# GpSimd instead of ScalarE casts the mLSTM chunk state to bf16, one step earlier in program order

## The chip, the cores and the metric

The kernel runs on the eight cores of one Trainium2 chip. Every core runs the same program on its own data: one prompt sequence of 2048 tokens and 16 decode sequences of 8 tokens. Nothing is exchanged between cores. The time is the device time in microseconds of the slowest core. The engines of a core are TensorE (PE, matmuls; PEld is its weight load), VectorE (DVE), ScalarE (ACT), GpSimd (POOL) and SyncE (SP, which here only issues DMAs).

## The reference, cut to what matters

One decoder layer: RMS norm, one combined input projection, a pooling branch and an mLSTM branch with four heads of width 256, gates, an output projection and a last RMS norm. The part that the change touches is the recurrence over the chunks of a head:

```python
s = jnp.einsum('bhtd,bhsd->bhts', q, k) * W
num = inter[..., None] * jnp.einsum('bhtd,bhde->bhte', q, C) + jnp.einsum('bhts,bhse->bhte', s, v)
...
C_new = decay[..., None, None] * C + jnp.einsum('bhs,bhsd,bhse->bhde', w_end, k, v)
```

`C` is the state of a head, a 256x256 matrix, and `n` is its normaliser, kept as one more column. The output of a chunk needs the state *before* that chunk.

## The kernel before

**Layout.** The prompt with its 16 meta tokens is cut into 17 chunks: chunk 0 has the 16 meta tokens, chunks 1 to 16 have 128 tokens each. The decode tokens are an 18th chunk, called SC. The state of a head is `C_st[h % 2]`, float32, 128 partitions x 2 x 257. TensorE needs it in bfloat16, in `C_bf[ct % 2]`, two buffers.

**Stages.** After loading, norm, and the pooling branch (to about 245 us in the profiled execution), one loop of `NSTEP` = 71 steps runs. Step s has a head h = s // 17 and a position t = s % 17. Each engine has its own program over the same steps, and the order in these programs is the order in which the engine works. There is no scheduler. The engines are tied by semaphores: `due(name, h, ct)` is a wait for one numbered event, `is_free(use)` a wait until a PSUM bank has been read.

**What TensorE does in step s**, in order: a projection unit named `before` (8 matmuls of 512 columns, L752), V and the transposed K of chunk t (`pe_vk`, L1055 and L1059), the scores of chunk t (`pe_S`, L1089), a unit named `after`, the transposes of chunk t-2's normed output (`pe_H5`, L1309), then for chunk t-1 `pe_NR` (L1174 scores times V, then L1177 q times `C_bf`), `pe_U` (L1186, the state's update) and `pe_T1` (L1240 and L1245, one decode sequence). At t = 9 of heads 0 to 2 `before` and `after` are four short units each, of 128 or 144 columns. From step 56 (head 3, t = 5) the units are halves of the output projection (L1348, 16 matmuls).

**The state's path.** `pe_U` for chunk ct runs in step ct+1, and `dve_U` in the same step adds it to the state (L1197 for ct = 0, L1200 for the others). In step ct+2 ScalarE casts the state to `C_bf` (`act_Cbf`, L1210), and `pe_NR` of chunk ct+1, at the end of that same step, reads it. `dve_U` of chunk ct+1 waits for that cast, since it overwrites the state.

**ScalarE's order in a step**: the evictions of the `before` units (L893 and L895 for the gates o and z, L884 for q and k), the normed output (`act_h4`, L1302, which waits for GpSimd's rstd), V and the scaled K (L1073, L1079), the cast L1210, `act_Csb` (L1232, which casts one decode state `sC` that a DMA brings), and then the evictions of the `after` units.

**GpSimd's order in a step**: a weight load in some steps (L538, L1666, a DMA issue), `pool_seq` for decode sequence t-1 (L1142, L1143), and `pool_rstd` for chunk t-1 (L1285, L1287), which waits for the last of VectorE's statistics (L1278). `dve_U` comes right after these statistics on VectorE. Then, in the output phase, `pool_out`.

**VectorE's order in a step**: the masked scores of chunk t (L1107), `dve_H5` (L1319), the statistics (L1267 to L1278), `dve_U` (L1200), `dve_T2` (L1252), and the gate product of z and o (L921, both operands in SBUF) where a z unit has been evicted. `pe_H5` needs the PSUM bank that L1107 reads.

Of the kernel before, what the change touches and what calls it, by code (L numbers as in the profile page):

```python
# [8 lines left out]
AF = mybir.ActivationFunctionType  # L9
# [54 lines left out]
def out_c0(ct):  # L64
    return TP if ct == SC else 128 * (ct - 1)
# [26 lines left out]
class Tally:  # L92
# [18 lines left out]
    def tick(self, name, *key):  # L111
        h = self.handle(name)
        self.count[name] += 1
        self.at[(name,) + key] = self.count[name]
        return h, 1
# [7 lines left out]
    def due(self, name, *key):  # L123
        h = self.handle(name)
        return h, (self.known[(name,) + key] if self.known is not None else 1)
# [108 lines left out]
def step_of(s):  # L234
    return divmod(s, 17)
# [108 lines left out]
def build_pass(known):  # L344
# [32 lines left out]
    with contextlib.ExitStack() as st:  # L377
        E = st.enter_context
        T = Tally(nc, st, known)
        tick, land, due = T.tick, T.land, T.due  # L380
# [10 lines left out]
        def is_free(use):  # L391
            return T.handle(f"free{bank_of[use]}"), nth_use[use]
# [103 lines left out]
        C_st = [cv.get([128, 2, 257]) for _ in range(2)]  # L496
        C_bf = [cv.get([128, 2, 258], BF16) for _ in range(2)]
# [246 lines left out]
        def pe_claim(pe, use):  # L744

            if use_before[use] is not None:
                pe.wait_ge(*is_free(use_before[use]))
            return bank_of[use]
# [248 lines left out]
        def v_of(h, ct):  # L997
            if ct == SC:
                return va_s[h % 2]
            if h == 3 and ct >= 3:  # L1000
                return v3t[ct - 3]
            return va[(17 * h + ct) % 3]

        def v_ready(eng, h, ct):

            eng.wait_ge(*(is_free(("v3", ct)) if h == 3 and 3 <= ct < SC else due("act_V", h, ct)))
# [4 lines left out]
        def s_of(ct):  # L1011
            return sTm[2 if ct == SC else ct % 2]
# [156 lines left out]
        def pe_NR(pe, h, ct):  # L1169
            c0 = out_c0(ct)  # L1170
            pe_claim(pe, ("NR", h, ct))
            pe.wait_ge(*is_free(("S", h, ct)))
            v_ready(pe, h, ct)
            pe.matmul(out=ps[:, 3, 0:257], lhsT=s_of(ct)[:, :], rhs=v_of(h, ct)[:, 0:257], start=True, stop=False)  # L1174
            pe.wait_ge(*due("act_Cbf", h, ct - 1))
            for dc in range(2):
                ins = pe.matmul(out=ps[:, 3, 0:257], lhsT=qT[:, dc, c0:c0 + 128], rhs=C_bf[(ct - 1) % 2][:, dc, 0:257], start=False, stop=(dc == 1))  # L1177
            ins.then_inc(*tick("pe_NR", h, ct))
# [11 lines left out]
        def dve_U(dve, h, ct):  # L1190
            C = C_st[h % 2]
            dve.wait_ge(*due("pe_U", h, ct))
            if ct == 0:
                if h >= 2:
                    dve.wait_ge(*due(f"Cout{h % 2}", h - 2))
                    dve.wait_ge(*due("pool_nP", h - 2))
                dve.tensor_copy(out=C[:], in_=ps[:, 4:6, 0:257]).then_inc(*freed(("U", h, ct)))  # L1197
            else:
                dve.wait_ge(*due("act_Cbf", h, ct - 1))
                dve.scalar_tensor_tensor(out=C[:], in0=C[:], scalar=dec(h, ct), in1=ps[:, 4:6, 0:257], op0=ALU.mult,  # L1200
                                         op1=ALU.add).then_inc(*freed(("U", h, ct)))

        def act_Cbf(act, h, ct):

            act.wait_ge(*is_free(("U", h, ct)))
            if ct >= 2:
                act.wait_ge(*due("pe_NR", h, ct - 1))
            elif h >= 1:
                act.wait_ge(*due("pe_NR", h - 1, 15 + ct))
            act.activation(out=C_bf[ct % 2][:, :, 0:257], in_=C_st[h % 2][:], func=AF.Copy).then_inc(*tick("act_Cbf", h, ct))  # L1210

        def pool_nP(pool, h):

            pool.wait_ge(*is_free(("U", h, 16)))
            pool.tensor_copy(out=nP[:, 2 * h:2 * h + 2], in_=C_st[h % 2][:, :, 256]).then_inc(*tick("pool_nP", h))
# [241 lines left out]
        def scalar_program(act):  # L1457
            for j in range(6):
                act_tile(act, j)
            for b in BL:  # L1460
                for i, u in enumerate(units_load(b)):
                    act_unit(act, u)
                    j = 6 + 4 * BL.index(b) + i
                    if j < 18:
                        act_tile(act, j)
            act_gates1(act)
            for u in (("sprev", 0), ("sprev", 1), ("utok", 0)):
                act_unit(act, u)
            ks = units_fm("k", 0)
            for u in ks[0:3]:  # L1470
                act_unit(act, u)
            act_gates2(act)
            act_unit(act, ks[3])
            act_unit(act, ks[4])
            act_gates3(act)
            act_nT(act)
            for u in units_pool():
                act_unit(act, u)
            act.wait_ge(*due("pool_ones"))
            act.wait_ge(*due("ppout0", 2))  # L1480
            act.wait_ge(*due("ppout1", 3))
            for s in range(NSTEP):
                h, t = step_of(s)
                before, after = fill_of(s)
                for u in before:
                    act_unit(act, u)
                if s >= 2:
                    h2, t2 = step_of(s - 2)
                    if t2 >= 1 and h2 < 4:
                        act_h4(act, h2, t2)  # L1490
                if s < 68 and t == 0:
                    act_vk(act, h, SC)
                if s < 68:
                    act_vk(act, h, t)
                if s >= 2:
                    h2, t2 = step_of(s - 2)
                    if t2 < 16 and h2 < 4:
                        act_Cbf(act, h2, t2)
                if s < 68 and t >= 1:
                    act_Csb(act, h, t - 1)  # L1500
                for u in after:
                    act_unit(act, u)
                if s >= 2:
                    h2, t2 = step_of(s - 2)
                    if t2 == 16:
                        act_h4(act, h2, SC)
                if s >= 56:
                    act_out(act, s - 56)
                if s == 69:
                    act_nP(act)  # L1510
            for j in range(15, 17):
                act_out(act, j)
# [60 lines left out]
        def gpsimd_program(pool):  # L1573
# [40 lines left out]
            for s in range(NSTEP):  # L1614
                h, t = step_of(s)
# [37 lines left out]
                if s >= 1:  # L1653
                    h1, t1 = step_of(s - 1)
                    if h1 < 4 and t1 >= 1:
                        pool_rstd(pool, h1, t1)
                        if t1 == 16:
                            pool_rstd(pool, h1, SC)
                            pool_nP(pool, h1)
                if s >= 56:  # L1660
                    pool_out(pool, s - 56)
            for j in range(15, 17):
# [125 lines left out]
```

## Time and profile before

| | us |
|---|---|
| median of 3 runs | 721.46 (720.19 to 721.63) |
| the profiled execution | 723.92 |
| its slowest core (7), first to last instruction | 722.4 |
| the other cores | 716.6 to 718.3 |
| busy on core 7: PE / DVE / ACT / POOL | 676.7 / 407.9 / 327.4 / 178.8 |

A row of a timeline gives start, duration, engine, line, operation, output and inputs, count, and in brackets the idle time just before with what ended it. A row of waits gives who waited for whom, the total, how many times, and the longest. Idle time of an engine that does not set the end costs nothing.

### The profile page before, as it was taken

The numbers are of one execution on the slowest core, as the hardware profiler recorded it, in microseconds if no ns is written. First come the engines' busy times: TensorE is split into PE (matmuls) and PEld (weight loads), VectorE is DVE, ScalarE is ACT, GpSimd is POOL, SyncE is SP. The second block draws the span as 40 slices with busy tenths as digits, with TensorE's granted clock in tenths as the row PEclk, the third lists the DMA queues.
The fourth block names the chain that finished last, engine by engine and source line by source line (L and its number), as shares of the span: only waits on it lengthen the run. The fifth ranks groups of instructions, "written<-read, shape, count | busy, mean of one in ns | idle before, by whom it ended". The sixth has DMA issues, their size and how long they took to land.

```text
span 722.4 us, 15895 instructions; the slowest of 8 cores (716.6 to 722.4 us)
## 1 busy us (share of the span) xinstructions
PE 676.7 (94%) x4481; PEld 388.6 (54%) x4481; DVE 407.9 (56%) x933; ACT 327.4 (45%) x694; POOL 178.8 (25%) x405
## 2 busy tenths in 40 slices
PE   1897999999999989999999999998999899999995
PEld 1653454544444546655566666565666655555542
DVE  2862525647355356565566565564664456676652
ACT  2743343333423356555556555565565533343321
POOL 2521000000000223333334232342332323332220
PEclk9998999999999999999999999999999999999998
DMA  8996214105011133343455432464433965667652
GB/s 207 286 248 97 44 29 74 30 15 101 4 32 59 30 73 86 110 129 89 103 127 137 103 104 88 103 147 118 117 90 103 188 197 176 205 195 189 196 180 88
DMA packets 50820, 84.84 MB, mean 117 GB/s; under 512 B 4110, under 2 KB 39058, under 8 KB 50722
## 3 DMA queue, kind: packets, MB, share of 16 engines
q1 hardware_dynamic: 45266, 64.41, 29.1%
q0 software_dynamic: 5472, 19.42, 15.9%
q8 instruction: 42, 0.69, 0.4%
q14 instruction: 40, 0.33, 0.1%
HBM read 75.83 MB, written 27.85 MB: 144 GB/s over the span
## 4 chain that ended last, share of the span: by engine, by line
PE 87%; DMA 5%; DVE 3%; issue 2%; ACT 1%; SPq 0%; POOL 0%; DVEq 0%; POOLq 0%; ACTq 0%
PE ps L752 47%; PE ps L1348 16%; PE ps L1055 7%; DMA yT<-xp 4%; PE ps L1177 2%; PE ps L1186 2%; PE ps L772 2%; PE ps L1240 2%; PE ps L1245 2%; PE ps L1037 1%; DMA reg_a<-sC 1%; PE ps L1309 1%; PE ps L1059 1%; PE ps L1089 1%; PE ps L1174 1%
## 5 line engine op out<-in xcount | busy, mean ns | idle before, releaser
L752 PE MATMUL ps<-xnT,wslot 128*128 128x512 bf16 (+2 forms) x1920 | 384.6, 351 | 5.2 <-ACT reg_t L893 3.3
L752 PEld LDWEIGHTS ps<-xnT,wslot 128*128 128x128 bf16 x1920 | 171.4, 99 | 167.8 <-issue 11.8
L1348 PE MATMUL ps<-wslot,yT 128*128 128x512 bf16 x544 | 121.9, 379 | 0.0
L1285 POOL TENSOR_TENSOR stt<-stt,mhalf 128x1 f32<-128x1 f32 x68 | 38.9, 572 | 279.0 <-DVE stt L1278 279.0
L1319 DVE SCALAR_TENSOR_TENSOR yT<-ps,mh,yT 128x128 bf16<-128x128 bf16 x136 | 41.5, 346 | 77.0 <-PE ps L1309 76.9
L1348 PEld LDWEIGHTS ps<-wslot,yT 128*128 128x128 bf16 x544 | 52.6, 98 | 58.0
L1055 PE MATMUL ps<-wslot,xnT 128*128 128x256 bf16 (+1 forms) x464 | 60.1, 273 | 0.6 <-DVE yT L957 0.4
L1143 POOL TENSOR_SCALAR reg_g<-reg_a,Wf 128x256 bf16<-128x256 bf16 x64 | 59.3, 927 | 0.0
L1055 PEld LDWEIGHTS ps<-wslot,xnT 128*128 128x128 bf16 (+1 forms) x464 | 44.5, 97 | 17.4 <-issue 1.5
L1107 DVE SCALAR_TENSOR_TENSOR reg_a<-ps,EX,cst 128x128 bf16<-128x128 f32 x68 | 23.8, 349 | 53.3 <-PE ps L1089 49.6
L893 ACT ACTIVATE reg_t<-ps 128x512 f32<-128x512 f32 (+1 forms) x40 | 21.3, 532 | 68.7 <-PE ps L752 67.1
L937 DVE TENSOR_TENSOR_SCAN yT<-reg_a 128x2448 f32<-128x2448 f32 x6 | 31.5, 5258 | 34.0 <-ACT reg_a L851 33.7
L538 POOL DMA_DIRECT2D wslot<-wi x28 | 16.1, 578 | 137.8 <-PE ps L784 71.5
L1302 ACT ACTIVATE reg_a<-ps,stt 128x256 bf16<-128x256 f32 x68 | 38.2, 561 | 23.6 <-POOL stt L1287 23.2
L1200 DVE SCALAR_TENSOR_TENSOR reg_a<-reg_a,EX,ps 128x514 f32<-128x514 f32 x64 | 48.0, 750 | 1.3 <-issue 0.4
L1252 DVE SCALAR_TENSOR_TENSOR reg_a<-reg_a,EX,ps 128x512 f32<-128x512 f32 x64 | 47.4, 741 | 0.0
L1369 ACT ACTIVATE junk<-xnT 128x1024 bf16<-128x1024 f32 x17 | 18.0, 1056 | 57.6 <-DVE xnT L1364 57.6
L877 ACT ACTIVATE yT<-ps 128x512 bf16<-128x512 f32 (+1 forms) x40 | 21.1, 532 | 47.0 <-PE ps L752 47.0
L884 ACT ACTIVATE kT<-ps 128x512 bf16<-128x512 f32 (+1 forms) x40 | 21.4, 536 | 45.8 <-PE ps L752 45.6
L1232 ACT ACTIVATE reg_b<-reg_a 128x512 bf16<-128x512 f32 x64 | 40.1, 626 | 2.4 <-DMA reg_a<-sC 2.4
L1210 ACT ACTIVATE reg_a<-reg_a 128x514 bf16<-128x514 f32 x64 | 40.4, 632 | 0.0
L884 ACT ACTIVATE qT<-ps 128x512 bf16<-128x512 f32 (+1 forms) x40 | 21.3, 531 | 42.2 <-PE ps L752 42.2
(167 smaller groups left out, 835.9 us busy)
## 6 DMA issues: line engine op xcount, KB each, us to landing
reg_a<-sC SPq DMA_DIRECT2D x64, 256.0 KB, 3.0
C_sample<-reg_a SPq DMA_DIRECT2D x64, 256.0 KB, 2.2
wslot<-wi POOLq DMA_DIRECT2D x28, 512.0 KB, 6.6
yT<-xp SPq DMA_DIRECT2D x16, 512.0 KB, 11.6
xnT<-xp SPq DMA_DIRECT2D x16, 512.0 KB, 5.3
y_prompt<-xnT SPq DMA_DIRECT2D x16, 512.0 KB, 5.9
wslot<-wo POOLq DMA_DIRECT2D x8, 512.0 KB, 8.7
C_prompt<-reg_a SPq DMA_DIRECT2D x4, 256.0 KB, 3.5
```

What stands on the lines that cost most here:

```text
L752: ins = pe.matmul(out=ps[:, bank, 0:n], lhsT=wt[:, k, f0:f0 + 128], rhs=xnT[:, k, c0:c0 + n], start=(k == 0), stop=(k == 7))
L884: act.activation(out=dst, in_=ps[:, bank, 0:n], func=AF.Copy, scale=1.0 if x == "q" else 1.0 / 16).then_inc(*freed((x, row, b)))
L1055: pe.matmul(out=ps[0:L, bank, 0:256], lhsT=xnT[:, k, c0:c0 + L], rhs=wv[:, k, :], start=(k == 0), stop=(k == 7))
L1143: pool.tensor_scalar(out=kwm[J % 3][:, :], in0=ktok[h % 2][:, :], scalar1=Wf[h % 2][:, j:j + 1], scalar2=None, op0=ALU.mult).then_inc(*tic ...
L1200: dve.scalar_tensor_tensor(out=C[:], in0=C[:], scalar=dec(h, ct), in1=ps[:, 4:6, 0:257], op0=ALU.mult, op1=ALU.add).then_inc(*freed(("U", ...
L1210: act.activation(out=C_bf[ct % 2][:, :, 0:257], in_=C_st[h % 2][:], func=AF.Copy).then_inc(*tick("act_Cbf", h, ct))
L1232: act.activation(out=Csb[J % 2][:], in_=Cf[J % NCF][:], func=AF.Copy).then_inc(*tick("act_Csb", h, j))
L1252: dve.scalar_tensor_tensor(out=Cf[J % NCF][:], in0=Cf[J % NCF][:], scalar=dec_s(h, j), in1=ps[:, 7, :].rearrange("p (d e) -> p d e", e=256 ...
L1285: pool.tensor_tensor(out=s[:, 11:12], in0=s[:, 10:11], in1=mhalf[:, :], op=ALU.pow).then_inc(*tick("pool_pow", i))
L1302: act.activation(out=h_of(ct)[:, :], in_=ps[:, bank_of[use], 0:256], func=AF.Identity, scale=s[:, 11:12], bias=s[:, 12:13]).then_inc(*free ...
L1319: ins = dve.scalar_tensor_tensor(out=yv, in0=ph_of()[:, dc, :], scalar=mh2[:, 2 * h + dc:2 * h + dc + 1], in1=yv, op0=ALU.mult, op1=ALU.mult)
L1348: ins = pe.matmul(out=ps[:, bank, :], lhsT=yT[:, ic, c0:c0 + 128], rhs=wt[:, o0:o0 + 512], start=(ic == 0), stop=(ic == 15))
```

## The change

The cast leaves ScalarE's program, where it stood in step ct+2 behind L1079, and enters GpSimd's, where it stands in step ct+1 behind `pool_rstd`. It is the same data (128 x 514 elements, float32 to bfloat16) and there are as many casts (64). It waits for the same things: the state's update of chunk ct (`is_free(("U", h, ct))`) and the last read of the buffer that it overwrites (`pe_NR` of chunk ct-1). TensorE (L1175) and VectorE (L1199) wait for the new event in place of the old one.

```diff
@@ pe_NR
-            pe.wait_ge(*due("act_Cbf", h, ct - 1))
+            pe.wait_ge(*due("pool_Cbf", h, ct - 1))
@@ dve_U
-                dve.wait_ge(*due("act_Cbf", h, ct - 1))
+                dve.wait_ge(*due("pool_Cbf", h, ct - 1))
@@
-        def act_Cbf(act, h, ct):
-
-            act.wait_ge(*is_free(("U", h, ct)))
+        def pool_Cbf(pool, h, ct):
+
+            pool.wait_ge(*is_free(("U", h, ct)))
             if ct >= 2:
-                act.wait_ge(*due("pe_NR", h, ct - 1))
+                pool.wait_ge(*due("pe_NR", h, ct - 1))
             elif h >= 1:
-                act.wait_ge(*due("pe_NR", h - 1, 15 + ct))
-            act.activation(out=C_bf[ct % 2][:, :, 0:257], in_=C_st[h % 2][:], func=AF.Copy).then_inc(*tick("act_Cbf", h, ct))
+                pool.wait_ge(*due("pe_NR", h - 1, 15 + ct))
+            pool.tensor_copy(out=C_bf[ct % 2][:, :, 0:257], in_=C_st[h % 2][:]).then_inc(*tick("pool_Cbf", h, ct))
@@ scalar_program, behind act_vk(act, h, t)
-                if s >= 2:
-                    h2, t2 = step_of(s - 2)
-                    if t2 < 16 and h2 < 4:
-                        act_Cbf(act, h2, t2)
@@ gpsimd_program, behind pool_rstd and pool_nP
+                    if h1 < 4 and t1 < 16:
+                        pool_Cbf(pool, h1, t1)
```

ScalarE, head 0, step t = 9. Before, from the normed output on:

```order
L1302 ACTIVATE reg_a<-ps,stt2 128x256 [waits pool_h,pe_H5]
L1073 ACTIVATE reg_a<-ps 128x256 [waits pe_vk,pe_U]
L1079 ACTIVATE reg_a<-ps,EX 128x256 [waits pe_U]
L1210 ACTIVATE reg_a<-reg_a 128x2x257 [waits free4,pe_NR]
L1232 ACTIVATE reg_b<-reg_a 128x512 [waits cf0,pe_T1]
L893 ACTIVATE reg_t<-ps 128x128 [waits pe_o,dve_gate_y]
L895 ACTIVATE reg_t<-ps 128x128 [waits pe_z,dve_gate_y]
L884 ACTIVATE kT<-ps 128x144 [waits pe_k] x2
```

The same place now:

```order
L1302 ACTIVATE reg_a<-ps,stt2 128x256 [waits pool_h,pe_H5]
L1073 ACTIVATE reg_a<-ps 128x256 [waits pe_vk,pe_U]
L1079 ACTIVATE reg_a<-ps,EX 128x256 [waits pe_U]
L1232 ACTIVATE reg_b<-reg_a 128x512 [waits cf0,pe_T1]
L893 ACTIVATE reg_t<-ps 128x128 [waits pe_o,dve_gate_y]
L895 ACTIVATE reg_t<-ps 128x128 [waits pe_z,dve_gate_y]
L884 ACTIVATE kT<-ps 128x144 [waits pe_k] x2
```

L1210 has gone, and L1232 and the `after` evictions behind it stand one instruction nearer to L1079.

GpSimd, head 0, steps t = 2 to 4 (`pool_rstd`, a weight load, `pool_seq`). Before:

```order
L1285 TENSOR_TENSOR stt0<-stt0,mhalf 128x1 [waits dve_st]
L1287 TENSOR_SCALAR stt0<-stt0 128x1 [waits pool_pow]
L538 DMA wslot7<-wi 128x2048
L1142 COPY reg_b<-reg_g 128x2x8 [waits pe_T1]
L1143 TENSOR_SCALAR reg_g<-reg_a,Wf0 128x256
L1285 TENSOR_TENSOR stt1<-stt1,mhalf 128x1 [waits dve_st]
L1287 TENSOR_SCALAR stt1<-stt1 128x1 [waits pool_pow]
L1142 COPY reg_b<-reg_g 128x2x8 [waits pe_T1]
```

The same place now:

```order
L1285 TENSOR_TENSOR stt0<-stt0,mhalf 128x1 [waits dve_st]
L1287 TENSOR_SCALAR stt0<-stt0 128x1 [waits pool_pow]
L1210 CAST reg_a<-reg_a 128x2x257 [waits free4]
L538 DMA wslot7<-wi 128x2048
L1142 COPY reg_b<-reg_g 128x2x8 [waits pe_T1]
L1143 TENSOR_SCALAR reg_g<-reg_a,Wf0 128x256
L1285 TENSOR_TENSOR stt1<-stt1,mhalf 128x1 [waits dve_st]
L1287 TENSOR_SCALAR stt1<-stt1 128x1 [waits pool_pow]
L1210 CAST reg_a<-reg_a 128x2x257 [waits free4,pe_NR]
L1142 COPY reg_b<-reg_g 128x2x8 [waits pe_T1]
```

A cast stands behind each L1287, ahead of the next step's weight load and `pool_seq`; `free4` is the state's update, `pe_NR` the buffer's last read.

## Rows read from the trace of the kernel before

**Rows 1.** The page's first line.
```profile
span 722.4 us, 15895 instructions; the slowest of 8 cores (716.6 to 722.4 us)
```
**Rows 2.** Busy time by stretch: length, then PE, PEld, DVE, ACT, POOL, clock, DMA share, GB/s.
```profile
245.00:702.00 457.00, 442.96 (x3044) 267.98 (x3043) 276.26 (x776) 232.73 (x492) 148.56 (x320) 1.00 0.49 134
578.00:702.00 124.00, 124.00 (x694) 64.23 (x693) 81.55 (x190) 45.36 (x85) 35.50 (x83) 1.00 0.63 195
```
**Rows 3.** Waits of TensorE, 245 to 702 us.
```profile
PE ps L752 <- ACT reg_t L893: 3.3, 3, 2.1
PE ps L1309 <- DVE reg_a L1107: 2.8, 4, 0.8
...
PE ps L1177 <- ACT reg_a L1210: 1.6, 2, 1.3
```
**Rows 4.** Waits of GpSimd over the whole span.
```profile
POOL stt L1285 <- DVE stt L1278: 279.0, 68, 11.1
```
**Rows 5.** Timeline of head 0, the first state and its first reader.
```profile
255.14 0.69 DVE L1197 COPY reg_a<-ps 128x514 f32<-128x514 f32 x1 [1.70 <-PE ps L1186]
...
257.85 0.27 PE L1174 MATMUL ps<-reg_a 128*128 128x257 bf16 x1
...
258.63 0.64 ACT L1210 ACTIVATE reg_a<-reg_a 128x514 bf16<-128x514 f32 x1
...
259.41 0.38 PE L1177 MATMUL ps<-reg_a,qT 128*128 128x257 bf16 x2 [1.29 <-ACT reg_a L1210]
```
**Rows 6.** Timeline of head 0, step t = 9.
```profile
298.74 0.64 ACT L1210 ACTIVATE reg_a<-reg_a 128x514 bf16<-128x514 f32 x1
...
299.78 0.28 ACT L893 ACTIVATE reg_t<-ps 128x128 f32<-128x128 f32 x1
...
300.20 1.16 PE L752 MATMUL ps<-xnT,wslot 128*128 128x144 bf16 x16 [0.60 <-ACT reg_t L893]
```
**Rows 7.** Timeline of head 2, steps t = 8 and 9.
```profile
492.53 0.62 POOL L1666 DMA_DIRECT2D wslot<-wo  x1 [0.15 <-issue]
...
492.90 0.42 SPq L1679 DMA_DIRECT2D reg_a<-sC  x1
...
501.98 0.63 ACT L1232 ACTIVATE reg_b<-reg_a 128x512 bf16<-128x512 f32 x1 [1.35 <-DMA reg_a<-sC]
...
502.92 1.16 PE L752 MATMUL ps<-xnT,wslot 128*128 128x144 bf16 x16 [2.06 <-ACT reg_t L893]
```
**Rows 8.** GpSimd's groups by form: count, busy us, mean ns of one, idle before.
```profile
L1143 POOL TENSOR_SCALAR reg_g<-reg_a,Wf 128x256 bf16<-128x256 bf16 x64 | 59.3, 927 | 0.0
...
L1142 POOL COPY reg_b<-reg_g 128x16 bf16<-128x16 bf16 x64 | 12.7, 199 | 2.7 <-ACT reg_a L1075 1.5 <-POOL reg_g L1131 0.9
...
L1131 POOL COPY reg_g<-qT 128x256 bf16<-128x256 bf16 x4 | 1.6, 404 | 0.2 <-POOL reg_b L1611 0.2
```
**Rows 9.** The page's costliest groups: the cast on ScalarE.
```profile
L1210 ACT ACTIVATE reg_a<-reg_a 128x514 bf16<-128x514 f32 x64 | 40.4, 632 | 0.0
```
**Rows 10.** Timeline of head 2, around step t = 8, a step of full length.
```profile
492.12 0.27 POOL L1287 TENSOR_SCALAR stt<-stt 128x1 f32<-128x1 f32 x1 [0.47 <-POOL stt L1285]
...
493.11 0.35 DVE L1107 SCALAR_TENSOR_TENSOR reg_a<-ps,EX,cst 128x128 bf16<-128x128 f32 x1 [0.75 <-PE ps L1089]
...
494.50 0.28 PE L1309 MATMUL ps<-ident,reg_a 128*128 128x128 bf16 x2
...
494.72 0.39 PE L1177 MATMUL ps<-reg_a,qT 128*128 128x257 bf16 x2
...
496.75 0.57 POOL L1285 TENSOR_TENSOR stt<-stt,mhalf 128x1 f32<-128x1 f32 x1 [2.48 <-DVE stt L1278]
```
**Rows 11.** Timeline of head 2, end of step t = 8.
```profile
497.85 0.93 POOL L1143 TENSOR_SCALAR reg_g<-reg_a,Wf 128x256 bf16<-128x256 bf16 x1
497.93 0.93 DVE L921 SCALAR_TENSOR_TENSOR yT<-reg_t 128x512 bf16<-128x512 f32 x1
```
**Rows 12.** Durations of L921, 245 to 722 us: min/median/max ns.
```profile
L921 DVE SCALAR_TENSOR_TENSOR yT<-reg_t x30: 281/693/933, 251.0 to 546.9; 128x512 bf16<-128x512 f32 x24, 128x128 bf16<-128x128 f32 x6
```

## The prediction

> **What bounds the kernel now.** First the busy time by stretch. In the recurrent loop from 245 to 702 us TensorE is busy for 442.96 of 457 us, and in the output phase from 578 to 702 us for all of 124 [rows 2]. ScalarE has 232.73 and GpSimd 148.56 us of work in the same stretch, so neither is the bound, and taking work off ScalarE is worth only what TensorE waits for ScalarE. All that the change could ever give is the 14.0 us in which TensorE is idle there; what lies before 245 us is not touched.
>
> Then TensorE's waits in that stretch [rows 3]. Two of them end on ScalarE and have the cast in or before them: the read of the bf16 state waits for the cast itself, 1.6 us in 2 places, and the short units of t = 9 wait for the eviction L893, 3.3 us in 3 places, one for each of heads 0 to 2. The 2.8 us behind L1107 are VectorE's and stay.
>
> Then GpSimd's waits: it stands still 279.0 us for VectorE's statistics, 68 times, 4.1 us each on average [rows 4]. There is room for a cast in a step, but the room has an edge, worked out below.
>
> The sum is made against the profiled execution: 723.92 us, of which 722.4 is the span of the slowest core [rows 1] and 1.5 lies around it. That is 2.5 us above the median of the runs, 721.46. The sum is subtracted from both alike.
>
> **The change part by part.**
>
> *The cast leaves ScalarE.* 64 x 632 ns = 40.4 us of busy time [rows 9]. Nearly all of it lay beside TensorE's work. On the path were these:
> - The first state. Its update ends at 255.14 + 0.69 = 255.83, but ScalarE comes to the cast only at 258.63, behind the evictions of the next step, and TensorE waits 1.29 us for it [rows 5]. Put one step earlier, the cast can start at about 255.9. TensorE asks for it at 257.85 + 0.27 = 258.12, so any cast under 2.2 us makes the wait vanish: 1.3 us. What is late next there is nothing: V, the scores and the decode operands of that step are done.
> - The second such wait is the rest of the 1.6 us: 0.3 us, by the same reasoning.
> - t = 9 of head 0. ScalarE runs L1210 at 298.74, the decode cast L1232, then L893 at 299.78, and TensorE waits 0.60 us for it [rows 6]. Without L1210 the eviction comes some 0.6 us earlier (0.63, less the overlap of neighbours). 0.6 us back; and the same in head 1, since 3.3 - 2.1 leaves 1.2 for the two: 1.2 us.
> - t = 9 of head 2. Here TensorE waits 2.06 us, but ScalarE itself was held for 1.35 us by the DMA that brings the decode state [rows 7]. If this transfer lands when it did, the cast's removal gives nothing; if it is not late, all 2.1 go. See the next but one paragraph. I take 0.6 us, the part that the other two heads show, with ends of 0 and 2.1.
>
> Sum: 1.3 + 0.3 + 1.2 + 0.6 = 3.4 us, with ends of 2.8 and 4.9.
>
> *The cast comes to GpSimd.* No row shows a float32 to bf16 cast there. From below: the copies, 16 elements in 199 and 256 in 404 ns, are 0.85 ns per element more, so 199 + 498 x 0.854 = 624 ns for 514. From above: L1143, with a scale, takes 927 ns for 256, in proportion 1.86 us for 514 [rows 8]. I take 0.65 us, since the operation is a copy with another type, and keep 0.6 to 1.9. Does it fit? In a full step L1287 ends at 492.12 + 0.27 = 492.39 and VectorE's update, which starts with the statistics' end, is done by then. TensorE reads the state at 494.72 [rows 10]. That leaves 2.33 us, 2.1 with a semaphore's way at both ends. Both 0.65 and 1.9 fit, the latter barely. For GpSimd's own next work: the idle time before the next L1285 is 2.48 us in the row [rows 10], so its rstd is not later either, and `pool_seq`, which now starts a cast later, works a step ahead of its reader. VectorE's update of the next chunk waits for the cast too, but stands even later in the step than the read. Cost: nothing, under cover of GpSimd's idle time; if that cover is gone, each further 0.1 us costs 0.1 us per step. In the output phase the cast also stands ahead of `pool_out`, whose result VectorE needs; TensorE has no wait on VectorE there, and VectorE is busy 81.55 of 124 us [rows 2]. Nothing.
>
> *The weight loads on GpSimd's queue* are issued a cast later, 0.65 to 1.9 us. TensorE waits for none of them now. One matters otherwise: at 492.53 GpSimd issues an output weight load, and 0.4 us later SP issues the decode state load that is then late [rows 7]. With the cast in front, the weight load is issued at about 493.2, behind that transfer instead of ahead of it. That speaks for more than 0.6 us in head 2; against it, the two still share the engines for most of their time. Other loads may fall on decode transfers that are in time now, so I count neither.
>
> *VectorE and GpSimd side by side.* L921 reads two operands from SBUF. Beside L1143 it takes 0.93 us [rows 11] where the median is 0.69 [rows 12]: 0.24 us more. L1143 reads 256 elements and the cast 514, so I estimate 0.24 x 514 / 256 = 0.48 us for a L921 beside the cast. In a full step the update L1200, the decode update and then L921 would end near 492.4 + 0.69 + 0.24 + 0.48 = 493.8, L1107 (0.35) behind it near 494.2, and TensorE needs L1107's bank at 494.50 [rows 10]. Nothing, with 0.3 us to spare.
>
> The Trainium skill (SBUF — State Buffer, Who interferes with whom) states that a VectorE instruction with two SBUF inputs and a GpSimd instruction that reads SBUF block each other fully, for the whole of the one that came first. By that rule L921 at 497.93 would have waited for L1143's end at 498.78 and lasted until 499.47; the row has it end at 498.86, so here the trace does not bear out the full blocking.
>
> **The rivals.**
>
> *Within the noise.* The waits move instead of vanishing: the 1.3 and 0.3 us come back, but at t = 9 the next ring (L1079, or a decode state that now arrives relatively later) takes the 1.8 us, and a shifted weight load costs a us somewhere. 723.9 - 1.6 + 1.0 gives a median of 720.9. For it: head 2 shows that the DMA stands right behind ScalarE's order. Against: heads 0 and 1 show no DMA wait.
>
> *The edge is passed: slower.* If the cast takes longer than 2.1 us, `pe_NR` waits for GpSimd in nearly every step. For a cast of 2.6 us the update-cast-read chain is late by some 0.3 us (in steps without the hold-up of 0.47 us before L1287 in [rows 10] the room is 2.4) in about 45 full steps of heads 0 to 2: 13 us, less the 3.4, a median near 731. For it: GpSimd's L1143 needs 3.6 ns per element, and float32 input has no row. Against: both copies in [rows 8] are far below.
>
> *Full blocking.* If the cast, L1142 and L1143 hold the read side whole and without a gap, L921 would begin only at 492.4 + 0.65 + 0.2 + 0.93 = 494.2, L1107 would end near 495.2, and TensorE would wait 0.7 us at each of the 24 large L921 of [rows 12]: 17 us less 3.4, a median near 735. That is the page's rule at its strongest; the row against it is the one above, so it gets little.
>
> *More than the sum.* Head 2's transfer comes in time (2.1 for 0.6 us): a median of 716.6.
>
> **How the numbers follow.** Likeliest: 3.4 us off, 721.46 - 3.4 = 718.1; with its own ends 716.6 to 718.7, and some tenths of scatter between runs. Chances: forecast with the greater gain 0.74, within the noise 0.17, edge passed 0.06, full blocking 0.03. A measurement of this kernel can tell about 0.2% (1.4 us) from no change. So faster 0.74, same 0.17, slower 0.09. The range for 8 in 10 reaches from 716.2 (the greater gain with the scatter) to 720.9 (the noise case).
>
> **What would show it.** L1210 stands on GpSimd with 64 instructions of about 0.65 us, and ScalarE's busy time is down by 40 us. The waits L1177 behind L1210 are gone. L893's waits fall from 3.3 to 0.6 or less, apart from a late decode transfer. GpSimd's 279 us of waiting fall by about the casts' time. TensorE's idle time from 245 to 702 us, 14.0 us, is about 10.6. Wrong would be: L1177 or L1309 of TensorE waiting for GpSimd or VectorE in many steps, a cast above 2 us, or more waits for decode transfers than the one of now.

## Result and profile after

| | before | after |
|---|---|---|
| median of 15 runs, us | 722.48 (720.19 to 723.99) | 717.87 (715.70 to 720.51) |
| ratio, with 95% interval | | 0.9944 (0.9931 to 0.9958) |
| span of the profiled run's slowest core | 722.4 | 717.1 |
| first to last L1107, median of the cores (range) | 426.2 (425.2 to 428.2) | 420.5 (420.2 to 424.8) |

The ratio is 4.05 us off 722.48; the two medians themselves are 4.6 apart. The last row is a measure that is used throughout below: the time from the first start of L1107 on a core to its last, which covers the recurrent loop and leaves out the start-up; the distance between two neighbouring L1107 is one step's length. By it the loop is 5.7 us shorter in the median of the cores, but on core 6 it is 424.8 us, hardly shorter than before, and the slowest core makes the time.

The page of after, first lines, answers to [rows 1]:

```profile
span 717.1 us, 15822 instructions; the slowest of 8 cores (710.1 to 717.1 us)
...
PE 668.8 (93%) x4408; PEld 389.7 (54%) x4481; DVE 409.4 (57%) x933; ACT 295.2 (41%) x630; POOL 221.3 (31%) x469
```

GpSimd's groups over the span (line, engine, operation, tile, count | busy us, mean ns | idle before and its releasers), against [rows 4, 8]:

```profile
L1210 POOL CAST reg_a<-reg_a 128x514 bf16<-128x514 f32 x64 | 39.9, 623 | 7.4 <-DVE reg_a L1197 6.9 <-issue 0.3 <-DVE reg_a L1200 0.2
L1285 POOL TENSOR_TENSOR stt<-stt,mhalf 128x1 f32<-128x1 f32 x68 | 39.0, 573 | 229.8 <-DVE stt L1278 229.8
L1142 POOL COPY reg_b<-reg_g 128x16 bf16<-128x16 bf16 x64 | 19.4, 303 | 2.6 <-ACT reg_a L1075 1.5 <-POOL reg_g L1131 0.9
```

The 64 casts take 0.62 us each and fill idle time that GpSimd had: its wait for the statistics falls from 279.0 to 229.8 us. The copy behind the cast is 0.1 us longer than before; the last section comes back to it.

TensorE's waits on core 3 of after, one with no late transfer, 240 to 702 us (waits, times, longest), against [rows 3]:

```profile
PE ps L1309 <- DVE reg_a L1107: 2.8, 4, 0.8
PE ps L1151 <- DVE yT L1319: 2.2, 3, 0.8
PE ps L752 <- ACT reg_t L893: 0.5, 1, 0.5
```

No read L1177 waits any more, L893 holds TensorE once (in head 2) instead of three times, and the 2.8 us behind L1107 have stayed. In this stretch TensorE is busy 452.32 of 462 us, so 9.7 us are idle; [rows 2] had 14.0 in 457.

**The first state**, same core, against [rows 5] (start, length, engine, line, with the wait before it):

```profile
248.57 0.69 DVE L1197 COPY reg_a<-ps 128x514 f32<-128x514 f32 x1 [1.70 <-PE ps L1186]
...
249.41 0.61 POOL L1210 CAST reg_a<-reg_a 128x514 bf16<-128x514 f32 x1 [6.89 <-DVE reg_a L1197]
...
251.28 0.27 PE L1174 MATMUL ps<-reg_a 128*128 128x257 bf16 x1
251.39 0.39 PE L1177 MATMUL ps<-reg_a,qT 128*128 128x257 bf16 x2
```

The cast begins 0.15 us behind the update and has been over for 1.3 us when TensorE comes. L1177 starts 0.11 us behind L1174, where it was 1.56. That step goes from 5.77 to 3.99 us.

**Step t = 9 of head 0**, same core, against [rows 6]:

```profile
290.18 0.63 ACT L1232 ACTIVATE reg_b<-reg_a 128x512 bf16<-128x512 f32 x1
...
290.43 1.34 PE L752 MATMUL ps<-xnT,wslot 128*128 128x128 bf16 x16 [0.49 <-ACT reg_a L1079]
290.70 0.28 ACT L893 ACTIVATE reg_t<-ps 128x128 f32<-128x128 f32 x1
...
291.19 0.28 ACT L895 ACTIVATE reg_t<-ps 128x128 f32<-128x128 f32 x1 [0.22 <-PE ps L752]
```

The eviction L893 comes right behind the decode cast L1232 now, and the 0.60 us for which TensorE waited for it are gone from its waits. The 0.49 us behind L1079 are not new. The kernel before has them too, at the same place:

```profile
298.99 0.61 PE L752 MATMUL ps<-xnT,wslot 128*128 128x128 bf16 x8 [0.49 <-ACT reg_a L1079]
```

From this row's start to the start of L1309 behind the short units it took 2.20 us (298.99 to 301.19) and takes 1.68 now (290.43 to 292.11), so 0.52 us came back there; that is what [rows 6] has for one instruction between L1210 and L893 (298.74 to 299.78 for two). The matmuls from L1309 to L1245 and on to the next L752 then take 1.30 us where they took 1.11, so 0.19 is lost again, and the step is 0.33 us shorter (7.22 to 6.89), not 0.6. No run shows where the 0.19 come from.

**Step t = 9 of head 2**, core 6 of after, the slowest, against [rows 7]:

```profile
485.73 0.27 POOL L1287 TENSOR_SCALAR stt<-stt 128x1 f32<-128x1 f32 x1 [0.17 <-DVE reg_a L1200]
485.93 0.62 POOL L1210 CAST reg_a<-reg_a 128x514 bf16<-128x514 f32 x1
...
486.49 0.62 POOL L1664 DMA_DIRECT2D wslot<-wo  x1
...
486.80 0.42 SPq L1677 DMA_DIRECT2D reg_a<-sC  x1
...
488.62 0.39 PE L1177 MATMUL ps<-reg_a,qT 128*128 128x257 bf16 x2
...
495.96 0.63 ACT L1232 ACTIVATE reg_b<-reg_a 128x512 bf16<-128x512 f32 x1 [2.10 <-DMA reg_a<-sC]
...
496.90 0.28 PE L752 MATMUL ps<-xnT,wslot 128*128 128x144 bf16 x2 [2.29 <-ACT reg_t L893]
```

The output weight load is issued 0.31 us ahead of the decode state load, as before (0.37), and the state comes 9 us after its issue. Here that step takes 10.57 us; on the other seven cores 6.98 to 7.42. Before, the eight cores had 7.30 to 10.57, four of them over 8.5.

The 2.29 us of waiting are 1.8 more than the 0.49 that this place has on a core in time, yet the step is 3.6 longer. The rest is TensorE's clock. Behind that wait its granted clock is 0.50, the lower of its two levels (1.2 GHz, not 2.4), for 3.4 us, from 497.2 to 500.6, which costs half of them, 1.7. A row of busy time by stretch, its columns those of [rows 2], and the transposes L1309, which take 0.28 us elsewhere:

```profile
497.30:500.50 3.20, 3.20 (x24) 2.69 (x22) 1.26 (x6) 0.58 (x2) 0.00 (x0) 0.50 0.00 0
```

```profile
498.56 0.42 PE L1309 MATMUL ps<-ident,reg_a 128*128 128x128 bf16 x2
```

In the kernel before the same happened on the two cores with the longest of these steps, core 2 (10.57 us, behind a wait of 2.31) and core 5 (9.91, behind 1.62). It did not on core 7, whose wait was 2.06 and whose step took 8.69.

### The profile page after: what moved, and what is told of

It is laid out like the page before. It is cut to its first block, busy times and chain, and to the rows that moved or that the text cites. A ratio compares the mean times of both kernels' runs of the same rounds, so it can differ in the third digit from the quotient of the medians.

```text
span 717.1 us, 15822 instructions; the slowest of 8 cores (710.1 to 717.1 us)
## 1 busy us (share of the span) xinstructions
PE 668.8 (93%) x4408; PEld 389.7 (54%) x4481; DVE 409.4 (57%) x933; ACT 295.2 (41%) x630; POOL 221.3 (31%) x469
## 4 chain that ended last, share of the span: by engine, by line
PE 83%; DMA 7%; issue 4%; DVE 4%; ACT 1%; SPq 0%; POOL 0%; DVEq 0%; ACTq 0%; POOLq 0%
PE ps L752 44%; PE ps L1348 16%; PE ps L1055 6%; DMA yT<-xp 4%; DMA reg_a<-sC 3%; PE ps L772 2%; PE ps L1186 2%; PE ps L1177 2%; PE ps L1240 2%; PE ps L1245 2%; PE ps L1037 2%; PE ps L1309 1%; PE ps L1089 1%; PE ps L1059 1%; PE ps L1174 1%
## 5 line engine op out<-in xcount | busy, mean ns | idle before, releaser
L752 PE MATMUL ps<-xnT,wslot 128*128 128x512 bf16 (+2 forms) x1863 | 373.7, 349 | 9.7 <-ACT reg_t L893 2.3
L752 PEld LDWEIGHTS ps<-xnT,wslot 128*128 128x128 bf16 x1920 | 171.4, 99 | 166.1 <-issue 9.0
L1348 PE MATMUL ps<-wslot,yT 128*128 128x512 bf16 x529 | 120.3, 379 | 0.7
L1285 POOL TENSOR_TENSOR stt<-stt,mhalf 128x1 f32<-128x1 f32 x68 | 39.0, 573 | 229.8 <-DVE stt L1278 229.8
L1143 POOL TENSOR_SCALAR reg_g<-reg_a,Wf 128x256 bf16<-128x256 bf16 x64 | 59.5, 929 | 0.0
L1107 DVE SCALAR_TENSOR_TENSOR reg_a<-ps,EX,cst 128x128 bf16<-128x128 f32 x68 | 23.8, 350 | 52.6 <-PE ps L1089 49.8
L1200 DVE SCALAR_TENSOR_TENSOR reg_a<-reg_a,EX,ps 128x514 f32<-128x514 f32 x64 | 48.0, 750 | 1.3 <-issue 0.4
L1232 ACT ACTIVATE reg_b<-reg_a 128x512 bf16<-128x512 f32 x64 | 40.2, 628 | 19.5 <-DMA reg_a<-sC 19.5
L893 ACT ACTIVATE reg_t<-ps 128x512 f32<-128x512 f32 (+1 forms) x40 | 21.3, 533 | 63.7 <-PE ps L752 63.6
L1210 POOL CAST reg_a<-reg_a 128x514 bf16<-128x514 f32 x64 | 39.9, 623 | 7.4 <-DVE reg_a L1197 6.9
L921 DVE SCALAR_TENSOR_TENSOR yT<-reg_t 128x512 bf16<-128x512 f32 (+1 forms) x40 | 29.6, 741 | 19.6 <-ACT reg_t L895 19.4
```

The source lines that it names most:

```text
L752: ins = pe.matmul(out=ps[:, bank, 0:n], lhsT=wt[:, k, f0:f0 + 128], rhs=xnT[:, k, c0:c0 + n], start=(k == 0), stop=(k == 7))
L1143: pool.tensor_scalar(out=kwm[J % 3][:, :], in0=ktok[h % 2][:, :], scalar1=Wf[h % 2][:, j:j + 1], scalar2=None, op0=ALU.mult).then_inc(*tic ...
L1210: pool.tensor_copy(out=C_bf[ct % 2][:, :, 0:257], in_=C_st[h % 2][:]).then_inc(*tick("pool_Cbf", h, ct))
L1232: act.activation(out=Csb[J % 2][:], in_=Cf[J % NCF][:], func=AF.Copy).then_inc(*tick("act_Csb", h, j))
L1285: pool.tensor_tensor(out=s[:, 11:12], in0=s[:, 10:11], in1=mhalf[:, :], op=ALU.pow).then_inc(*tick("pool_pow", i))
L1348: ins = pe.matmul(out=ps[:, bank, :], lhsT=yT[:, ic, c0:c0 + 128], rhs=wt[:, o0:o0 + 512], start=(ic == 0), stop=(ic == 15))
```

## Experiments

Loop is the measure above, median of the cores and range; it has less scatter than the time. The ratio is to the kernel before, measured alongside.

**1. The first state's cast alone.** GpSimd casts chunk 0 of each head, ScalarE all others in their old place; TensorE and VectorE wait for whichever engine casts.

```diff
-                    if h1 < 4 and t1 < 16:
+                    if h1 < 4 and t1 < 16 and t1 == 0:
                         pool_Cbf(pool, h1, t1)
@@ scalar_program, behind act_vk, as before the change
+                if s >= 2:
+                    h2, t2 = step_of(s - 2)
+                    if t2 < 16 and h2 < 4 and not (t2 == 0):
+                        act_Cbf(act, h2, t2)
```

> Only the cast of chunk 0 of each head is done by GpSimd in the early place; the other 60 casts stay on ScalarE in the old place. Theory A (a few places on TensorE's path carry the gain): the first state of head 0 gives 2.0 us between the scores of steps 2 and 3 and that of head 3 gives 0.67 us, as in the trace of the changed kernel, so about 2.7 us less than before (ratio 0.9963), and the steps t = 9 stay as before at 7.22 us. Theory B (what helps is 40 us less work on ScalarE): 4 of 64 casts leave, so about 0.3 us less than before (ratio 0.9996).

Measured: ratio 0.996 (0.9946 to 0.9974), 719.64 us; loop 423.2 (422.9 to 424.5). The first state's step is shorter by the same 1.8 us as in after. At t = 9 heads 0 and 1 stay at 7.22. Head 3's first step stays long, 8.40 us: the second listed wait of [rows 3], that of 0.3 us, isn't at chunk 0 of a head. It is the read of head 2's chunk 15, so this part of the expectation missed. The loop fell by 3.0 us in the median, more than the 1.8, since the step t = 9 of head 2 was 7.22 to 7.88 on all cores here and not up to 10.57. In this run and the next the weight load is issued 0.66 us ahead of the decode state load, not 0.37, and the state comes 6.0 to 8.0 us after its issue, where the kernel before has 7.6 to 9.2. Whether that distance is the reason is not settled: with 0.96 in experiment 8 one core is late again.

**2. The cast of chunk 7 alone**, the one that stood ahead of L1232 and L893 at t = 9: the same edit with `t1 == 7`.

> Only the cast of chunk 7 of each head, which stood in step t = 9, is done by GpSimd; 60 stay on ScalarE. Theory A: step t = 9 takes 6.9 instead of 7.22 us in heads 0 and 1, and in head 2 between 0 and 1.7 us less, by when the decode state lands: in all 0.6 to 2.3 us less than before (ratio 0.9992 to 0.9968); the first state's wait of 1.3 us stays. Theory B: about 0.3 us less than before.

Measured: ratio 0.997 (0.9959 to 0.998), 719.65 us; loop 424.1 (424.06 to 425.2). The step t = 9 is 6.9 in heads 0 and 1, 6.91 to 6.98 in head 2 (one core 7.41), and the first state's step stays 5.77. The two parts alone give 3.0 and 2.1 us of the loop's 5.7, with the missing late transfers in both; experiment 9 takes them out.

**3. The new place, the old engine.** ScalarE casts at the end of step ct+1, behind that step's evictions and so ahead of the next step's first one (L893), instead of in step ct+2. TensorE and VectorE wait for ScalarE's event again.

```diff
-                    if h1 < 4 and t1 < 16:
-                        pool_Cbf(pool, h1, t1)
@@ scalar_program
+                if s >= 1:
+                    h1, t1 = step_of(s - 1)
+                    if h1 < 4 and t1 < 16:
+                        act_Cbf(act, h1, t1)
```

> ScalarE casts, but in the new place: at the end of step ct+1, behind the evictions. Theory A (position): the first state and the t = 9 steps are served as in the changed kernel, about 718 us. Rival C (ScalarE's queue): the cast waits there for the state's update, which ends 0.3 us before ScalarE's next eviction would start, and takes 0.63, so that eviction is some 0.35 us late and TensorE's unit behind it waits for the bank in about 45 steps: 12 us or more lost, against 4 gained, near 730 us. If C holds, it is GpSimd's empty queue that the change needs, not the earlier place alone.

Measured: ratio 1.0162 (1.0144 to 1.018), 733.69 us; loop 437.6. The places that the change shortens are short here too: the first state's step takes 3.99 us, t = 9 takes 6.9 to 7.0 on nearly all cores, head 3's first step 7.71. But a full step takes 5.98 us where it took 5.65, and the step t = 8, whose end has the short units' evictions behind the cast, takes 8.2 to 8.5 us where it took 6.2 to 6.3; these three steps make 6 of the 17 us over after. Waits on core 1 from 240 us on, and a step of it:

```profile
ACT reg_a L1210 <- DVE reg_a L1200: 159.3, 59, 5.8
...
PE ps L752 <- ACT reg_t L893: 8.1, 18, 1.8
```

```profile
479.30 0.75 DVE L1200 SCALAR_TENSOR_TENSOR reg_a<-reg_a,EX,ps 128x514 f32<-128x514 f32 x1
...
480.20 0.63 ACT L1210 ACTIVATE reg_a<-reg_a 128x514 bf16<-128x514 f32 x1 [2.09 <-DVE reg_a L1200]
...
480.73 0.58 ACT L893 ACTIVATE reg_t<-ps 128x512 f32<-128x512 f32 x1
...
481.46 0.38 PE L752 MATMUL ps<-xnT,wslot 128*128 128x512 bf16 x1 [0.18 <-ACT reg_t L893]
```

ScalarE stands still for the update with its evictions queued behind the cast, and TensorE waits for those. So the earlier place alone doesn't give the gain: on this engine it costs 1.6%. Another engine's idle time is the other half of the change.

**4. The output weight load one step later** (after, with both `wo` loads of head 2 moved).

```diff
-                if h == 2 and t == 8:
+                if h == 2 and t == 9:
@@
-                if h == 2 and t == 10:
+                if h == 2 and t == 11:
```

> The changed kernel, with two output weight loads of head 2 moved a step later (from t = 8 to 9 and from t = 10 to 11), so that none is issued 0.3 us ahead of the decode state load that step t = 9 reads. Theory D (that weight load makes the transfer late): step t = 9 of head 2 takes 6.9 us on every core, instead of 7.0 to 10.6, and the time is 0.5 to 2 us under that of the changed kernel (717.9): near 716.7. Rival E (the transfer is late by the traffic of all eight cores, whoever stands ahead of it): no difference to the changed kernel beyond 0.5 us.

Measured: ratio 0.9927 (0.9914 to 0.9939), 716.35 us; loop 420.6 (420.3 to 421.8). Head 2 on core 6:

```profile
483.61 0.43 SPq L1677 DMA_DIRECT2D reg_a<-sC  x1
...
487.07 0.28 ACT L893 ACTIVATE reg_t<-ps 128x128 f32<-128x128 f32 x1 [0.95 <-PE ps L752]
...
488.94 0.62 POOL L1664 DMA_DIRECT2D wslot<-wo  x1
```

The state load of t = 9 has no weight load beside it. It comes 2.8 to 3.0 us after its issue on all eight cores, where after has 6.8 to 9.0, and the step takes 6.94 to 6.98. The late transfer is thus a collision with this weight load, and not a cost of the cast. The collision has moved rather than gone: the weight load now stands 0.31 us ahead of the next state load, which comes 7.7 to 8.8 us after its issue. There ScalarE waits for it at most 0.6 us, and the step keeps its 5.65.

**5. Three casts for one.** Up to head 3's start (17h + ct at most 53) GpSimd casts the same state twice more into scratch ahead of the real cast, some 1.1 us more.

```diff
+            if 17 * h + ct <= 53:
+                pool.tensor_copy(out=junk[:, 0:512].rearrange("p (d e) -> p d e", e=256), in_=C_st[h % 2][:, :, 0:256]).then_inc(*tick("pool_x", h, ct, 0))
+                pool.tensor_copy(out=junk[:, 512:1024].rearrange("p (d e) -> p d e", e=256), in_=C_st[h % 2][:, :, 0:256]).then_inc(*tick("pool_x", h, ct, 1))
```

> The changed kernel, but GpSimd makes two more casts of 512 elements into a scratch tile ahead of the real one, up to step 55. The cast's path grows from 0.61 to about 1.73 us (0.56 from start to start). Theory F (the edge of the prediction: 2.1 us by the rows of before; by the changed kernel's rows 2.69 us lie between the cast's start and TensorE's read in a full step, so 2.5): nothing is lost, the same as the changed kernel, ratio 0.994. Rival G (GpSimd's port: reads by GpSimd hold VectorE's two-input gate product L921, whose delay reaches TensorE over L1107): some 0.5 us at up to 24 places, so up to 12 us more than the changed kernel.

Measured: ratio 0.9926 (0.9911 to 0.9941), 716.15 us; loop 421.3 (421.1 to 421.7). The full step stays at 5.65 us; the first state's step is 0.69 longer, a few others some tenths. Two queues of core 0 in head 2:

```profile
486.82 0.42 SPq L1680 DMA_DIRECT2D reg_a<-sC  x1
487.63 0.62 POOL L1667 DMA_DIRECT2D wslot<-wo  x1
```

Now the weight load is 0.81 us behind the state load, and the step t = 9 takes 6.95 to 6.98 us on every core. The state comes 2.9 to 4.9 us after its issue. Two more casts in each step cost 0.8 us of loop and win back the late core.

**6. Four casts for one**, one more of the same.

> The same with three more casts: 2.3 us and a short wait. Theory F: just at the edge; where the gate product holds a cast the read is late by some tenths, so 0 to 6 us more than the changed kernel. Rival G: more than 12 us more.

Measured: ratio 0.9996 (0.9985 to 1.0006), 721.41 us; loop 424.9, 4.4 us over after. TensorE's waits on core 2:

```profile
PE ps L1177 <- POOL reg_a L1215: 1.4, 2, 0.8
```

The loss is not spread over the steps. Of the 27 steps that take 5.65 us in experiment 4, 17 still do. The first state's step takes 5.23 for 3.99, the step t = 13 of heads 0 to 2 takes 6.01 to 6.16 for 5.41 to 5.65, and the steps t = 4 to 6 are up to 0.4 longer, where the gate product L921 holds one of the casts. GpSimd on core 2:

```profile
272.12 0.61 POOL L1211 CAST junk<-reg_a 128x512 bf16<-128x512 f32 x1
272.67 1.08 POOL L1212 CAST junk<-reg_a 128x512 bf16<-128x512 f32 x1
...
274.25 0.61 POOL L1215 CAST reg_a<-reg_a 128x514 bf16<-128x514 f32 x1
```

**7. Six casts for one.**

> The same with five more casts: about 3.4 us. Theory F: the edge is passed. From TensorE's read to the next cast's start lie 3.0 us, so a step cannot be shorter than 3.0 + 3.4 = 6.4 us where a full one has 5.65: some 0.8 us in about 45 steps, 30 to 40 us more than the changed kernel, with TensorE's wait at L1177 standing behind GpSimd's cast. If the edge were set by GpSimd's busy time alone (2.9 + 2.8 us added per step, about 5.0 of 5.65), nothing would be lost.

Measured: ratio 1.0484 (1.0464 to 1.0505), 757.06 us; loop 459.7, 39 us over after. TensorE's wait on core 2, and one step of head 0 there:

```profile
PE ps L1177 <- POOL reg_a L1219: 22.1, 38, 1.9
```

```profile
269.19 0.61 POOL L1218 CAST junk<-reg_a 128x512 bf16<-128x512 f32 x1
269.75 0.61 POOL L1219 CAST reg_a<-reg_a 128x514 bf16<-128x514 f32 x1
...
270.51 0.38 PE L1177 MATMUL ps<-reg_a,qT 128*128 128x257 bf16 x2 [0.72 <-POOL reg_a L1219]
```

Casts in a row start 0.56 us apart. Three of them end 1.73 us after the first starts (2 x 0.56 + 0.61), four 2.29, six 3.41. In a full step of after 2.69 us lie between the cast's start and the read (485.93 to 488.62 above). Four casts fit in that, unless L921 holds one of them: then they take 2.74 (272.12 to 274.86). Six don't fit, and a full step takes 6.3 to 6.8 us instead of 5.65. So the edge of a full step lies between 2.3 and 2.7 us in this kernel, where one cast takes 0.61; the short steps have theirs earlier. Some of the 39 us are clock and not waiting as such: every core has the granted clock at 0.5 for 3.4 us two or three times in the loop, 1.7 us each.

**8. The cast on VectorE**, behind the update L1200 and the decode update.

```diff
-                    if h1 < 4 and t1 < 16:
-                        pool_Cbf(pool, h1, t1)
@@ vector_program
+                        if t1 < 16:
+                            dve_Cbf(dve, h1, t1)
```

> VectorE makes the cast, right behind its update of the state. Theory A (position, on any engine with room there): VectorE is busy 0.6 of the loop and has 0.7 us of idle time ahead of L1107 in a full step, so the same as the changed kernel within 1 us (ratio 0.994). Rival H (VectorE's own queue is on TensorE's path): the cast delays the gate product and L1107, TensorE's L1309 waits for L1107 in steps with a gate product, 0.3 us at 24 places or more: 3 to 8 us more than the changed kernel.

Measured: ratio 1.0048 (1.0035 to 1.0062), 725.02 us; loop 429.7 (428.7 to 433.4). VectorE's group and TensorE's waits on core 1:

```profile
L1210 DVE CAST reg_a<-reg_a 128x514 bf16<-128x514 f32 x64 | 28.0, 437 | 11.2 <-DVE reg_a L1200 10.5 <-DVE reg_a L1197 0.5
```

```profile
PE ps L1318 <- DVE reg_a L1107: 3.5, 5, 1.1
PE ps L1059 <- DVE reg_a L1261: 2.9, 5, 1.1
```

VectorE does the cast faster, 0.44 us, and still the kernel is slower than before. More than half of the loss, 5.1 of 9.2 us of loop against after, is in the output phase, where most steps go from 8.23 to 8.60 us and three to about 9: there TensorE's L1059 stands behind VectorE's decode update (L1261 here). Core 1 also has a late state load, with a step t = 9 of head 2 of 10.97 us and the granted clock at 0.5 for 3.4 us in it; the weight load was issued 0.98 us ahead.

**9. The moved weight load without the change**: before, with the edit of 4.

> The kernel before, all casts on ScalarE, with only the two output weight loads of head 2 moved a step later. In the trace of before step t = 9 of head 2 takes 7.3 to 10.6 us by core and those of heads 0 and 1 take 7.22. Theory D (the weight load issued 0.3 us ahead of the decode transfer makes it late): it takes 7.2 to 7.3 on every core, and the time is 0.5 to 2.5 us under before (ratio 0.9993 to 0.9965). Rival E (traffic of all cores): as before.

Measured: ratio 0.9974 (0.9959 to 0.9989), 720.68 us; loop 424.9 (424.9 to 426.0); head 2's t = 9 is 7.22 to 7.24 us on all cores, as heads 0 and 1 are in the kernel before. So 1.3 us of the loop's 5.7 lie in the collision and have nothing to do with where the cast runs, and 4.3 are left for the change (424.9 to 420.6, 9 against 4). Against this kernel, which has no late transfer, experiment 1 takes 1.7 us off the loop and experiment 2 takes 0.8; 0.7 of the rest is head 3's first step (8.39 to 7.71), and about 1.1 us are tenths in other steps.

**10 and 11. After again, and 4 again, side by side.**

> The changed kernel itself, beside the two shifted ones on one chip: ratio 0.9944 as measured, step t = 9 of head 2 between 6.98 and 10.6 us by core.

> The changed kernel with the two weight loads shifted, again, on the same chip as the changed kernel. If D holds: 0.5 to 2 us under the changed kernel in the same call, ratio near 0.9927 to before, every core at 6.9 to 7.0 us in step t = 9 of head 2. If the two are the same here, the gain of the shift is within the scatter of the start-up, and only the step's length is shown.

Measured: after 717.78 us, ratio 0.9922 (0.99 to 0.9945), loop 421.3 (420.2 to 422.6); with the moved load 716.84 us, 0.9913 (0.9896 to 0.993), loop 420.5 (420.2 to 422.8). Both beat before by more than their intervals. With the weight load moved in both kernels, the change is worth 3.8 us of time on this chip (720.68 to 716.84). Between the two the time decides nothing; what is shown is the step t = 9 of head 2, 6.91 to 6.98 us with the moved load on every core and 6.98 to 8.07 without.

## Why the prediction was right, and where its steps missed

The sign and the range (716.2 to 720.9) hold, and the time is near 718.1: 4.05 us were won (0.9944), in the second measurement 5.6 (0.9922), where 3.4 were forecast. The mechanism holds as well: a few places on TensorE's path carry the gain, and the cast costs nothing under GpSimd's idle time. That the total came so near is in part luck, since the terms missed in both directions, and 1.3 us of the loop's gain is a collision that struck fewer cores in this run. The sum's terms, one by one; lengths are of steps on core 3 of after against core 7 of before, experiments 1, 2, 4 and 9 as named:

| term | forecast | measured | shown by |
|---|---|---|---|
| first state, head 0 | 1.3 | 1.8, and 0.2 in the step behind it | 1 |
| second wait at L1177 | 0.3 | 0.7 | steps only |
| t = 9, heads 0 and 1 | 1.2 | 0.65 | 2 |
| t = 9, head 2 | 0.6 (0 to 2.1) | 0.3 without the collision (7.23 to 6.96); with it 1.6 against this core where in time, a loss of up to 1.9 where late | 2, 4, 9 |
| places that no wait is listed for | 0 | a few tenths each, some 1.1 together (9 against 4) | steps only |

- **First state: under-sized.** The mechanism is as written, the price isn't. The step was sized by its listed wait of 1.29 us, but it shrank by 1.78. The rest is in the gaps around the wait: L1174 to L1177 fell from 1.56 to 0.11 us (1.45), and L1177 to the next L752 from 1.32 to 0.99 (0.33).
- **Second wait: under-sized and in another place.** It is at head 3's t = 0, where L1177 at 551.96 waited 0.35 us for head 2's last cast; that step went from 8.38 to 7.71. No experiment isolates it; 1 only shows that it isn't a first state.
- **t = 9 in heads 0 and 1: over-sized by half.** The removed cast was sized by its duration, 0.63, less a little; by the starts in [rows 6] an instruction there is worth 0.52, and 0.52 is what came back behind L893. Of that 0.19 was lost again in the matmuls behind, so the step gained 0.33. The rival "within the noise" had L1079 take the wait over. It didn't: the 0.49 us behind L1079 stand in the trace of before and of after alike.
- **Head 2: the term was the least certain and came out at either of its ends.** Of the late steps of before that became short, the cast's leaving explains only 0.3 us; the rest is that the transfer came in time. The step ahead of it failed: the weight load at 492.53 was to be issued behind the decode load. It wasn't, it still went 0.31 us ahead (0.37 before). Two things were left out. The cast put only 0.35 us between L1287 and the weight load: 0.41 us from start to issue before (492.12 to 492.53), 0.76 now (485.73 to 486.49). And the L1287 of that step, which had been held for 0.47 us in [rows 10], is held for 0.17 now and stands 0.29 us earlier against SP's load (492.90 - 492.12 = 0.78, 486.80 - 485.73 = 1.07). On seven of the eight cores of the profiled run the step was short all the same; the eighth, core 6, has the longest span, 717.1 us, where the others have 710.1 to 714.1. That is the collision which the rival "within the noise" spoke of, on one core, and 1.7 of its 3.6 us are the halved clock, which the prediction had nowhere. Experiment 5 (0.81 us behind) puts the load where the prediction had it, 4 and 9 put it a step later, and then all cores are in time.
- **The cast's own price: right.** 0.62 us for 0.65.
- **The edge: right in kind, put too low.** 2.1 us by the rows of before. The step it was read from had L1287 held for 0.47 us; where it isn't, 2.69 us are there, and four casts of 2.29 fit. With six the loss is 39 us. The rival "the edge is passed" was a real mechanism, and one cast is about a quarter of the way to it.
- **Full blocking: refuted as a cost here.** Three casts in a row left the full step at 5.65 us. The estimate of 0.48 us for L921 beside a cast came out at 0.22.
- **TensorE without a wait on VectorE in the output phase: right for the cast on GpSimd** (steps 8.23 us in both), and experiment 8 shows that it isn't so with the cast on VectorE.
- **Idle time of TensorE, 14.0 to 10.6:** 9.7 on core 3.

What isn't settled: why experiments 1 and 2 had so few late transfers, what decides whether the clock falls, and what the few tenths at other places come from (t = 13 and t = 16 of head 0 are 0.2 us shorter each, while head 1 loses as much elsewhere).

## What to carry over

Work that feeds a reader one step later belongs on an engine that has idle time *at that point*, and what decides is the queue it stands in: the same cast in the same step gave 0.9944 on GpSimd, 1.0162 on ScalarE and 1.0048 on VectorE, though the cast itself took 0.62, 0.63 and 0.44 us. Measure the room before relying on it: put two or three extra copies of the moved operation in and see when the step grows. Size what a stop costs by the length of the step with it and without it, not from the listed wait alone. And where one core's step is much longer than its wait explains, look at its granted clock.

## What the runs showed of the hardware

**The listed wait is not the price of a stop.** 1.29 us listed, 1.78 in the step; 0.35 and 0.67; in experiment 3, 0.18 listed and 0.33 per step; in experiment 7, 22.1 us listed behind the cast and 39 us of loop, 3.4 of them by the clock on that core. At t = 9 it is the other way: 0.60 listed behind L893, and 0.33 gained when it went.

**A long wait of TensorE can halve its clock for 3.4 us, and that costs 1.7 more.** In the step t = 9 of head 2 the granted clock fell to 0.5 behind waits of 2.29 us (after, core 6), 2.31 and 1.62 (before, cores 2 and 5) and 2.84 (experiment 8, core 1), and stayed at 1.0 behind waits of 2.06 and 1.90 (before, cores 7 and 1). It never fell in this step where the wait was 1.44 us or less. The length of the wait alone doesn't decide it.

**VectorE and GpSimd hold each other unequally.** Core 3 of after:

```profile
259.33 0.61 POOL L1210 CAST reg_a<-reg_a 128x514 bf16<-128x514 f32 x1
...
259.57 0.91 DVE L921 SCALAR_TENSOR_TENSOR yT<-reg_t 128x512 bf16<-128x512 f32 x1
...
259.88 0.65 POOL L1142 COPY reg_b<-reg_g 128x16 bf16<-128x16 bf16 x1
...
260.52 0.92 POOL L1143 TENSOR_SCALAR reg_g<-reg_a,Wf 128x256 bf16<-128x256 bf16 x1
```

L921 starts 0.24 us into the cast and ends 0.22 later than one that runs alone (0.69). The copy of 16 elements behind the cast takes 0.65 instead of 0.20 and ends with L921, at 260.53 to 260.48. So GpSimd waits for VectorE's two-input instruction to its end, while VectorE is held only for a part of GpSimd's: beside the 0.93 us of L1143 in [rows 11] it lost 0.24. How far into a cast VectorE is held can be read from a second pair, in experiment 5 on core 0:

```profile
274.70 0.61 POOL L1211 CAST junk<-reg_a 128x512 bf16<-128x512 f32 x1 [0.16 <-issue]
274.73 1.13 DVE L921 SCALAR_TENSOR_TENSOR yT<-reg_t 128x512 bf16<-128x512 f32 x1
```

Here L921 starts 0.03 us into the cast and loses 0.44, above it starts 0.24 in and loses 0.22. Both come to some 0.46 us from the cast's start, before its end at 0.61. The Trainium skill (SBUF — State Buffer, Who interferes with whom) has each blocked for the whole of the one that came first. By these rows that holds for GpSimd behind VectorE and not, at full length, for VectorE behind GpSimd.

**The order of two issues 0.3 us apart decides up to 3.6 us of a step.** With the weight load 0.3 to 0.4 us ahead of the decode state load the state comes 6.5 to 9.2 us after its issue, on every core (before, after and 10). With it 0.8 us behind the state comes after 2.9 to 4.9 us, and with it a step away after 2.8 to 3.8 (4, 9 and 11). The reader of t = 9 comes about 7 us after the issue, so the first order puts the transfer on the edge, and which cores fall over it is scatter, since all run the same program: over 8.5 us the step was on four of eight in the kernel before and on one in after.
